# A decoder step on eight cores: cached attention values weighed and added by GpSimd, with TensorE summing over the partitions

## Chip, cores and metric

The kernel runs on all 8 cores of one Trainium2 chip, the same program on each. The metric is device time in microseconds of the slowest core, as the median of several runs; less is better.

## The reference, cut to what matters

One step of a hybrid decoder layer: forgetting attention (4 heads of 128) beside a gated DeltaNet (4 heads of 128), an output projection and a squared-ReLU MLP, for a prompt of 1024 tokens and for 8 sample sequences with one new token each. The change concerns the attention of the sample token over its cached pages (8 pages of 128 rows a sequence, found by a page table):

```python
def fox_attend(q, k, v, dq, dk, q_pos, k_pos):
    s = jnp.einsum('bqhd,bkhd->bhqk', q, k).astype(jnp.float32) * (HD_A ** -0.5)
    bias = jnp.swapaxes(dq, 1, 2)[:, :, :, None] - jnp.swapaxes(dk, 1, 2)[:, :, None, :]
    ...
    p = jax.nn.softmax(s, axis=-1)
    return jnp.einsum('bhqk,bkhd->bqhd', p.astype(v.dtype), v)
...
def sample_layer(...):
    v_all = jnp.concatenate([cv[page_table].reshape(DB, P, H_A, HD_A).astype(v.dtype), v], axis=1)
    ...
    fo = fox_attend(q, k_all, v_all, d_all[:, P:], d_all, q_pos, k_pos)
```

What is wanted of the last line for a core's one sequence: for each head h, the sum over 1024 cached rows of p[h, row] * v[row, h, :], plus the new token's own term.

## The kernel before

Each core computes 128 prompt tokens and one sample token. Columns of activations are tokens, so most tiles hold features on the 128 partitions. It goes in stages:

1. Input projections, 29 blocks of 128 columns (to about 280 us), with smaller tasks of attention and DeltaNet woven in.
2. The DeltaNet stage, eight chunks of 128 tokens in five rounds (p = 0 to 4) of six steps (`stage` 0 to 5). The four matmul groups of a chunk's chain are `mt` (L1652, PE, copied by ScalarE to MT), `ks` (L1663, keys times state), `state` (L1674), and at the end `own_out` (L1681, L1683). VectorE makes new values VN (L1318) from `ks` and the new state ST (L1329) from `state`. `ks` of a chunk waits for the state before it, `state` for VN: that is the recurrence.
3. Output projection (`wo_tile`, L1689), MLP (L1752 up, L1757 down), final norm. The MLP's weights come by SP's queue into 29 buffers; those from the third on are asked for only when the last new values are there (`vn_ready`).

Small tasks are woven into the rounds by a table written out by hand, `AUX_G`, keyed by (round, step): on every engine a loop over rounds and steps does the chunk's own work and then the task of that step. All of these tasks use bank 7 of PSUM, and each waits until the one before it in the table was taken out of it (semaphore `aux_taken`). Each engine executes its queue strictly in order.

The attention of the sample token is a row of such tasks. The scores of the 8 pages lie in `pp` (128 rows, 8 pages, 4 heads), and after task psum `pp` holds the weights (semaphore `sp_ready`). GpSimd gathers the value pages by 8 indirect DMAs of 128x512 (L727), pages 0 to 5 into `vp_a`, 6 and 7 into `vp_b`; each waits for a step of the recurrence, the last for VN of chunk 4. Then

- task spv (L1522, step (3, 5)): TensorE multiplies `pp` of a page (128x4, the stationary operand) with the page (128x512), 8 matmuls into 4 rows of 512 in PSUM. Each float32 matmul is two passes of the array, and the trace counts passes. VectorE copies the 4 rows to `sample_rows` (L1231);
- task pt7 (L1487, step (4, 0)): a product for the prompt's own output, waits for that copy since it uses the same bank;
- task spc (L1526, step (4, 1)): 4 small matmuls turn head h's part of row h into a column, and VectorE adds the new token's own term and writes `mix` (L1235), from which the output projection reads.

```python
                if name == "spv":
                    pe.wait_ge(sp_ready, 1)
                    pe.wait_ge(vpage_in, 16 * NPG)
                    for j in range(NPG):
                        last = pe.matmul(PS[0:H, 7, :], pp[:, j, :], value_page(j), start=(j == 0), stop=(j == NPG - 1))
                if name == "spc":
                    pe.wait_ge(aux_taken, taken(("spv", 0)))
                    for h in range(H):
                        last = pe.matmul(PS[:, 7, h:h + 1], sample_rows[:, chunk(h)], ident[0:H, h:h + 1], start=True, stop=True)
```

GpSimd has nothing to do behind its last gather.

Of the kernel before, what the change touches and what calls it, by code (L numbers as in the profile page):

```python
# [12 lines left out]
P = 128  # L13
# [50 lines left out]
for _g in range(1, NG):  # L64
# [16 lines left out]
    (0, 0): ("av", 3), (0, 1): ("pv", 3), (0, 2): ("ot", 0), (0, 3): ("qb", 0), (0, 4): ("dec7", 0),  # L81
    (1, 0): ("bias", 0), (1, 1): ("pred", 0), (1, 2): ("outer", 0), (1, 3): ("qk7", 0), (1, 4): ("so", 0),
    (2, 2): ("mxt", 0), (2, 3): ("mall", 0), (2, 5): ("psum", 0),
    (3, 5): ("spv", 0), (4, 0): ("pt7", 0), (4, 1): ("spc", 0),
}
SCORES = [(0, 3), (0, 4), (0, 5), (1, 0), (1, 1), (1, 3), (1, 4), (1, 5)]
AUX_AT = {t: i for i, t in enumerate(list(AUX.values()) + list(AUX_G.values()))}
# [56 lines left out]
def hymba_share(nc, xT, prm_d, win, wo, wup, wdn, tab_d, cache_k, cache_v, cache_lf, conv_in, ssm_in,  # L144
# [8 lines left out]
    with ctx:  # L153

        def sem(name):
            return ctx.enter_context(nc.semaphore(name))

        def place(name, shape, at, dt=F32):
            return nc.alloc_sbuf_tensor_at(name, shape, dt, offset=SBUF0 + at)
# [122 lines left out]
        def pair(name):  # L282
# [12 lines left out]
        assert at + 4160 <= RING_A  # L295
        pages = place("pages", [P, NPG, MIX], RING_A)
        vp_a, vp_b = place("vp_a", [P, 6, MIX], RING_A + 16384), place("vp_b", [P, 2, MIX], ACT_AT + 24576)
        sample_rows = place("sample_rows", [H, MIX], QT_AT + 10400)


        h_t, a2_t = (place(t, [P, KT, NO], RING_A + 4160 * i) for i, t in enumerate(("h_t", "a2_t")))
# [47 lines left out]
            "y5_made", "y5_ready", "z5_made", "x5_ready", "y6_made", "y6_ready", "z6_made", "x6_ready"))  # L349
        mt_made, mt_ready, ks_made, vn_ready, s_made, s_ready = (sem(s) for s in (  # L350
            "mt_made", "mt_ready", "ks_made", "vn_ready", "s_made", "s_ready"))
        idx_ready, kpage_in, vpage_in, clf_in = sem("idx_ready"), sem("kpage_in"), sem("vpage_in"), sem("clf_in")
        dec7_ready, dec7_exp, qg_ready, prod_ready, score_ready = (sem(s) for s in (
            "dec7_ready", "dec7_exp", "qg_ready", "prod_ready", "score_ready"))
# [35 lines left out]
        def taken(task):  # L390

            return IN_67[task] + 1
# [239 lines left out]
        def _(pool):  # L632
# [89 lines left out]
            for j in range(NPG):  # L722
                if j % 2:
                    pool.wait_ge(vn_ready, j // 2 + 1)
                else:
                    pool.wait_ge(s_ready, j // 2 + 1)
                pool.indirect_dma_start(out=value_page(j), out_offset=None, in_=cache_v,  # L727
                                        in_offset=bass.IndirectOffsetOnAxis(ap=idx[:, j:j + 1], axis=0)).then_inc(vpage_in, 16)

        @block.scalar  # L730
        def _(act):
# [263 lines left out]
        def _(dve):  # L995
# [146 lines left out]
            def aux(name, i):  # L1142
# [85 lines left out]
                    link(dve.tensor_tensor(s1[:, SELFE, :], s1[:, SELFE, :], s1[:, INV, :], ALU.mult))  # L1228
                    dve.tensor_tensor(s1[:, T4, :], s1[:, SELFE, :], vO[:, :, SC], ALU.mult).then_inc(sp_ready, 1)
                if name == "spv":  # L1230
                    dve.tensor_copy(sample_rows[:, :], PS[0:H, 7, :]).then_inc(aux_taken, 1)  # L1231
                if name == "spc":
                    dve.wait_ge(sp_ready, 1)
                    dve.memset(mix[:, 0:H, SC + 1:NO], 0.0)
                    dve.tensor_tensor(mix[:, 0:H, SC], PS[:, 7, 0:H], s1[:, T4, :], ALU.add).then_inc(aux_taken, 1)  # L1235
                    dve.wait_ge(aux_taken, taken(("spc", 0)))

            def decayed(i):

# [161 lines left out]
        def _(pe):  # L1401
# [8 lines left out]
            def aux(name, i):  # L1410
# [105 lines left out]
                    pe.wait_ge(sj_ready, 1)  # L1516
                    last = pe.matmul(PS[:, 7, 0:H], ones[:, :], s1[:, SJ, :], start=True, stop=True)
                if name == "spv":
                    pe.wait_ge(sp_ready, 1)
                    pe.wait_ge(vpage_in, 16 * NPG)  # L1520
                    for j in range(NPG):
                        last = pe.matmul(PS[0:H, 7, :], pp[:, j, :], value_page(j), start=(j == 0), stop=(j == NPG - 1))  # L1522
                if name == "spc":
                    pe.wait_ge(aux_taken, taken(("spv", 0)))
                    for h in range(H):
                        last = pe.matmul(PS[:, 7, h:h + 1], sample_rows[:, chunk(h)], ident[0:H, h:h + 1], start=True, stop=True)  # L1526
                last.then_inc(aux_made, 1)

            def first_high(n, g):
# [163 lines left out]
            for p in range(NT // 2 + 1):  # L1693
                c0, more = 2 * p, p < NT // 2
                for stage in range(6):
                    if stage == 0 and more:
                        y5(c0)
                        y5(c0 + 1)
                    if stage == 1 and p:
                        mt(c0 - 1)  # L1700
                        ks(c0 - 2)
                    if stage == 2:
                        if more:
                            z5(c0)
                            z5(c0 + 1)
                        if p:
                            state(c0 - 2)
                    if stage == 3:
                        if more:
                            y6(c0)  # L1710
                            y6(c0 + 1)
                        if p:
                            ks(c0 - 1)
                    if stage == 4:
                        if more:
                            z6(c0)
                            z6(c0 + 1)
                        else:
                            pe.wait_ge(vn_ready, NT - 1)
                            own_out(NT - 1)  # L1720
                        if p:
                            state(c0 - 1)
                    if stage == 5 and more:
                        mt(c0)
                    if (p, stage) in AUX_G:
                        aux(*AUX_G[p, stage])
                    if not more and stage == 3:

                        pe.wait_ge(x6_ready, NT)
                        pe.wait_ge(wo_in, 16 * KT)  # L1730
                        pe.wait_ge(aux_taken, taken(("spc", 0)))
                        for t in range(2):
                            wo_tile(t, 0, H)

# [169 lines left out]
```

## Time and profile before

| what | value |
|---|---|
| median of 3 runs | 508.76 us (508.48 to 510.16) |
| the profiled execution | 509.55 us |
| its span, core 4, the slowest | 507.8 us |
| spans of the cores | 495.2 to 507.8 us |
| TensorE busy (matmul) | 479.4 us, 94% |
| VectorE, ScalarE, GpSimd busy | 213.8, 153.7, 61.4 us |
| HBM traffic | mean 156 GB/s |

The time of an execution is that of its slowest core with a little around it, here 1.7 us. Times of a row count from the start of that core's span. A row of the timeline merges neighbouring instructions of one line. TensorE's weight loads (PEld) run beside its matmuls (PE).

### The profile page before, as it was taken

How to read it: one execution, taken by the hardware profiler on the slowest of the kernel's cores; microseconds unless marked ns; L12 is line 12 of the kernel's file. 1: busy time of each engine (PE TensorE's matmuls, PEld its weight loads, DVE VectorE, ACT ScalarE, POOL GpSimd, SP SyncE). 2: the span in 40 equal slices, each digit the busy share in tenths (PEclk: the TensorE clock that was granted, in tenths of full speed). 3: DMA queues.
4: the chain of work that ended last, by engine and by line, in shares of the span. 5: the costliest groups of instructions: out<-in, count | busy, mean ns of one | idle time of the engine just before them, and what ended most of it. 6: DMA issues, size and time to landing. Idle time of an engine off the chain costs nothing.

```text
span 507.8 us, 8513 instructions; the slowest of 8 cores (495.2 to 507.8 us)
## 1 busy us (share of the span) xinstructions
PE 479.4 (94%) x3564; PEld 457.4 (90%) x3564; DVE 213.8 (42%) x475; ACT 153.7 (30%) x344; POOL 61.4 (12%) x62
## 2 busy tenths in 40 slices
PE   0999999999989999999999989989899999999996
PEld 0689999999989999999999889985699999999996
DVE  1796875664742089394303274743322000000003
ACT  2964644634563522031210341443011000000001
POOL 4001100000001881111024101220000000000000
PEclk9999999999989999999999986999899999999999
DMA  8704833101682731100717842893099999997001
GB/s 223 240 4 166 276 80 93 49 1 43 170 286 85 171 121 43 41 2 14 157 39 209 271 125 63 271 261 134 1 294 311 346 334 325 335 329 317 1 2 42
DMA packets 57192, 79.64 MB, mean 157 GB/s; under 512 B 15922, under 2 KB 41666, under 8 KB 56770
## 3 DMA queue, kind: packets, MB, share of 16 engines
q1 hardware_dynamic: 55618, 74.89, 47.4%
q0 software_dynamic: 1536, 4.21, 3.0%
q8 instruction: 28, 0.46, 0.4%
q14 instruction: 10, 0.08, 0.1%
HBM read 70.13 MB, written 8.97 MB: 156 GB/s over the span
## 4 chain that ended last, share of the span: by engine, by line
PE 89%; DMA 4%; DVE 2%; issue 2%; ACT 1%; SPq 0%; DVEq 0%; ACTq 0%
PE PS L1752 11%; PE PS L1757 11%; PE PS L1588 11%; PE PS L1593 11%; PE PS L1589 11%; PE PS L1541 3%; PE PS L1689 3%; DMA lt_d<-lt_t 2%; PE PS L1580 2%; PE PS L1443 2%; DMA x_all<-xT 2%; PE PS L1623 2%; PE PS L1652 2%; PE PS L1614 2%; PE PS L1674 2%
## 5 line engine op out<-in xcount | busy, mean ns | idle before, releaser
L1588 PE MATMUL PS<-act_hi,hi_a 128*128 128x342 f32 x360 | 116.0, 326 | 0.0
L1589 PE MATMUL PS<-act_lo,hi_a 128*128 128x342 f32 x360 | 113.5, 320 | 0.0
L1588 PEld LDWEIGHTS PS<-act_hi,hi_a 128*128 128x128 f32 x360 | 68.0, 189 | 0.2
L1589 PEld LDWEIGHTS PS<-act_lo,hi_a 128*128 128x128 f32 x360 | 68.0, 189 | 0.1
L1593 PE MATMUL PS<-act_hi,lo_a 128*128 128x342 f32 x360 | 64.2, 320 | 0.0
L1752 PE MATMUL PS<-a_t,raw_c 128*128 128x130 f32 x512 | 59.1, 275 | 0.0
L1757 PE MATMUL PS<-u_t,raw_c 128*128 128x130 f32 x512 | 58.8, 275 | 0.0
L1593 PEld LDWEIGHTS PS<-act_hi,lo_a 128*128 128x128 f32 x360 | 58.3, 189 | 0.0
L1752 PEld LDWEIGHTS PS<-a_t,raw_c 128*128 128x128 f32 x512 | 58.2, 190 | 0.0
L1757 PEld LDWEIGHTS PS<-u_t,raw_c 128*128 128x128 f32 x512 | 58.0, 191 | 0.0
L1387 DVE SCALAR_TENSOR_TENSOR z_t<-PS,rs_t 128x390 f32<-128x390 f32 (+1 forms) x11 | 6.1, 553 | 100.8 <-PE PS L1752 93.8
L455 POOL TENSOR_TENSOR lo_a<-raw_a,hi_a 128x1024 fp32r<-128x1024 f32 x8 | 19.1, 2386 | 166.9 <-ACT hi_a L753 166.9
L989 ACT ACTIVATE u_t<-z_t 128x390 f32<-128x390 f32 (+1 forms) x11 | 5.7, 521 | 94.6 <-DVE z_t L1387 94.6
L753 ACT ACTIVATE hi_a<-raw_a 128x1024 fp32r<-128x1024 f32 x16 | 16.9, 1059 | 28.1 <-PE PS L1593 26.9
L1063 DVE TENSOR_TENSOR cb<-PS,rsb 128x342 f32<-128x342 f32 (+1 forms) x28 | 12.8, 479 | 25.5 <-PE PS L1593 21.8
L1541 PE MATMUL PS<-act_hi,hi_a 128*32 128x342 f32 (+1 forms) x48 | 10.3, 361 | 14.0 <-ACT act_hi L758 14.0
L1541 PEld LDWEIGHTS PS<-act_hi,hi_a 128*32 128x32 f32 (+1 forms) x48 | 7.3, 172 | 15.8 <-issue 13.5
L1121 DVE SCALAR_TENSOR_TENSOR acc<-cb,prm,acc 128x1024 f32<-128x1024 f32 x16 | 20.5, 1284 | 0.4
L744 ACT ACT_TABLE_LOAD x13 | 16.7, 1283 | 1.0 <-PEq L1882 0.8
L847 ACT ACTIVATE sc<-PS,arow 128x1024 f32<-128x1024 f32 x4 | 4.5, 1119 | 40.6 <-DVE arow L1180 24.7
L1013 DVE SCALAR_TENSOR_TENSOR act_lo<-x_all,prm,act_hi 128x342 fp32r<-128x342 f32 x24 | 11.9, 570 | 10.4 <-ACT act_hi L758 10.4
L1689 PE MATMUL PS<-mix,wo_t 128*128 128x130 f32 x128 | 15.8, 286 | 0.0
(314 smaller groups left out, 707.8 us busy)
## 6 DMA issues: line engine op xcount, KB each, us to landing
raw_c<-wup SPq DMA_DIRECT2D x32, 512.0 KB, 18.6
raw_c<-wdn SPq DMA_DIRECT2D x32, 512.0 KB, 18.4
raw_a<-win SPq DMA_DIRECT2D x19, 512.0 KB, 5.6
x_all<-xT SPq DMA_DIRECT2D x3, 1368.0 KB, 15.1
wo_t<-wo SPq DMA_DIRECT2D x8, 512.0 KB
ahead_b<-win SPq DMA_DIRECT2D x6, 512.0 KB, 9.6
kn_d<-nat SPq DMA_DIRECT2D x4, 512.0 KB, 4.2
bv_d<-nat SPq DMA_DIRECT2D x4, 512.0 KB, 5.5
```

Source lines behind the costliest of these rows:

```text
L455: eng.tensor_tensor(lo, raw, hi.bitcast(F32), ALU.subtract).then_inc(w_lo_done, 1)
L744: act.preload_act_table_set(name)
L753: act.activation(hi, raw, ACT.Copy).then_inc(w_hi_done, 1)
L1063: ins = dve.tensor_tensor(cb[:, m % 2, 3 + a:3 + a + w], src, f, ALU.mult)
L1121: link(dve.scalar_tensor_tensor(out[:, 0:w], c[:, f + i:SEQ + i], col(PR_CONV + CW * j + i), out[:, 0:w], ALU.mult, ALU.add))
L1541: pe.matmul(PS[0:m, bank(n, g), 0:G3], w[:, k, 0:m], act_hi[:, g, k], start=(w is hi and k == 0), stop=False)
L1588: pe.matmul(out, hi[:, k, :], act_hi[:, g, k], start=(k == 0), stop=False)
L1589: pe.matmul(out, hi[:, k, :], act_lo[:, g, k], start=False, stop=False)
L1593: last = pe.matmul(out, lo[:, k, :], act_hi[:, g, k], start=False, stop=(k == KT - 1))
L1689: last = pe.matmul(PS[:, 1 + t // 3, NO * (t % 3):NO * (t % 3 + 1)], wo_t[k][:, chunk(t)], mix[:, k, :], start=(t % 3 == 0 and k == 0), st ...
L1752: return pe.matmul(PS[:, g % 3, NO * i:NO * (i + 1)], w[:, chunk(k)], a2_t[:, k, :], start=(i == 0 and k == 0), stop=(k == KT - 1), skip_g ...
L1757: return pe.matmul(PS[:, 4 + t // 3, NO * (t % 3):NO * (t % 3 + 1)], w[:, chunk(t)], u_t[f // TRI % 4][:, f % TRI, :], start=(f == 0 and t ...
```

## The change

Task spc is gone, and task spv is another one, at step (4, 2) instead of (3, 5), behind pt7. GpSimd, behind its last gather, waits for the weights and for all eight pages, multiplies each page in place by its weights (each of the four numbers of a row spread over 128 columns), adds pages 3 to 5 onto 0 to 2, and then pages 6 and 7 onto 0 and 1. TensorE waits for that (`pv_added`) and sums the three pages that are left over the partitions: for each head three matmuls with 128 columns of a page as the stationary operand and a column of ones as the moving one, straight into the column that spc made before. VectorE adds the own term to it as before.

```diff
-    (3, 5): ("spv", 0), (4, 0): ("pt7", 0), (4, 1): ("spc", 0),
+    (4, 0): ("pt7", 0), (4, 2): ("spv", 0),
...
-        sample_rows = place("sample_rows", [H, MIX], QT_AT + 10400)
...
+        pv_made, pv_added = sem("pv_made"), sem("pv_added")
...
+            pool.wait_ge(sp_ready, 1)
+            pool.wait_ge(vpage_in, 16 * NPG)
+            for j in range(NPG):
+                v = value_page(j).rearrange("p (h d) -> p h d", h=H)
+                last = pool.tensor_tensor(v, v, per_head(pp[:, j, :]), ALU.mult)
+            last.then_inc(pv_made, 1)
+            pool.wait_ge(pv_made, 1)
+            pool.tensor_tensor(vp_a[:, 0:3, :], vp_a[:, 0:3, :], vp_a[:, 3:6, :], ALU.add).then_inc(pv_added, 1)
+            pool.wait_ge(pv_added, 1)
+            pool.tensor_tensor(vp_a[:, 0:2, :], vp_a[:, 0:2, :], vp_b[:, :, :], ALU.add).then_inc(pv_added, 1)
...
                 if name == "spv":
-                    dve.tensor_copy(sample_rows[:, :], PS[0:H, 7, :]).then_inc(aux_taken, 1)
-                if name == "spc":
                     dve.wait_ge(sp_ready, 1)
                     dve.memset(mix[:, 0:H, SC + 1:NO], 0.0)
                     dve.tensor_tensor(mix[:, 0:H, SC], PS[:, 7, 0:H], s1[:, T4, :], ALU.add).then_inc(aux_taken, 1)
-                    dve.wait_ge(aux_taken, taken(("spc", 0)))
+                    dve.wait_ge(aux_taken, taken(("spv", 0)))
...
                 if name == "spv":
-                    pe.wait_ge(sp_ready, 1)
-                    pe.wait_ge(vpage_in, 16 * NPG)
-                    for j in range(NPG):
-                        last = pe.matmul(PS[0:H, 7, :], pp[:, j, :], value_page(j), start=(j == 0), stop=(j == NPG - 1))
-                if name == "spc":
-                    pe.wait_ge(aux_taken, taken(("spv", 0)))
+                    pe.wait_ge(pv_added, 2)
                     for h in range(H):
-                        last = pe.matmul(PS[:, 7, h:h + 1], sample_rows[:, chunk(h)], ident[0:H, h:h + 1], start=True, stop=True)
+                        for j in range(3):
+                            last = pe.matmul(PS[:, 7, h:h + 1], vp_a[:, j, h * P:(h + 1) * P], ones[:, 0:1], start=(j == 0), stop=(j == 2))
...
-                        pe.wait_ge(aux_taken, taken(("spc", 0)))
+                        pe.wait_ge(aux_taken, taken(("spv", 0)))
```

The order of TensorE's queue at the seam of rounds 3 and 4, before (L1652 is `mt`, L1522 spv, L1487 pt7, L1663 `ks`, L1526 spc, L1674 `state`, L1689 the output projection):

```order
L1652 MATMUL PS<-KG_153,X_95 128x128 x4
L1522 MATMUL PS<-vp_a,pp 4x512 x6
L1522 MATMUL PS<-vp_b,pp 4x512 x2
L1487 MATMUL PS<-QKT,X_95 128x128 x4
L1652 MATMUL PS<-KG_154,X_95 128x128 x4
L1663 MATMUL PS<-ST,ckT 128x128 x4
L1526 MATMUL PS<-ident,sample_rows 128x1 x4
L1674 MATMUL PS<-VN_157,MT_155 128x128 x4
L1663 MATMUL PS<-ST,ckT 128x128 x4
L1689 MATMUL PS<-mix,wo_t_134 128x130
```

and now, at the same place, where the line numbers are five higher, those of pt7 and spv nine higher:

```order
L1657 MATMUL PS<-KG_153,X_95 128x128 x4
L1496 MATMUL PS<-QKT,X_95 128x128 x4
L1657 MATMUL PS<-KG_154,X_95 128x128 x4
L1668 MATMUL PS<-ST,ckT 128x128 x4
L1679 MATMUL PS<-VN_157,MT_155 128x128 x4
L1531 MATMUL PS<-ones,vp_a 128x1 x12
L1668 MATMUL PS<-ST,ckT 128x128 x4
L1694 MATMUL PS<-mix,wo_t_134 128x130
```

The matmuls on the value pages have gone from the end of round 3 to behind the `state` of chunk 6, ahead of the `ks` of chunk 7.

The end of GpSimd's queue now, with what each waits for, behind the first six gathers:

```order
L727 DMA vp_b<-cache_v,idx 128x512 [waits s_ready]
L727 DMA vp_b<-cache_v,idx 128x512 [waits vn_ready]
L734 TENSOR_TENSOR vp_a<-vp_a,pp 128x512 [waits vpage_in,sp_ready]
L734 TENSOR_TENSOR vp_a<-vp_a,pp 128x512 x5
L734 TENSOR_TENSOR vp_b<-vp_b,pp 128x512 x2
L737 TENSOR_TENSOR vp_a<-vp_a 128x1536 [waits pv_made]
L739 TENSOR_TENSOR vp_a<-vp_a,vp_b 128x1024 [waits pv_added]
```

Ten operations stand where the queue ended before, the first behind a wait for all eight pages.

## Rows read from the trace of the kernel before

**Rows 1.** The page: matmul and other busy time, and granted clock in 40 slices.

```profile
PE 479.4 (94%) x3564; PEld 457.4 (90%) x3564; DVE 213.8 (42%) x475; ACT 153.7 (30%) x344; POOL 61.4 (12%) x62
...
PEclk9999999999989999999999986999899999999999
```

**Rows 2.** The list of cores: span and mean granted clock.

```profile
core 0: 497.0 us, clock 1.000
...
core 4: 507.8 us, clock 0.980
```

**Rows 3.** Timeline of core 4, 349 to 358 us: start, duration, engine, line, count, idle before.

```profile
349.90 5.31 PE L1522 MATMUL PS<-vp_a,pp 128*4 128x512 f32 x12
...
350.50 1.27 ACT L932 ACTIVATE KG<-kn_g,kgs 128x128 f32<-128x128 f32 x4
...
355.05 1.88 PE L1522 MATMUL PS<-vp_b,pp 128*4 128x512 f32 x4
...
356.97 0.68 DVE L1231 COPY sample_rows<-PS 4x512 f32<-4x512 f32 x1 [7.46 <-PE PS L1522]
...
357.70 1.16 PE L1487 MATMUL PS<-QKT,X 128*128 128x128 f32 x8 [0.77 <-DVE sample_rows L1231]
```

**Rows 4.** Timeline of core 4, 358 to 370 us.

```profile
358.70 1.06 PE L1652 MATMUL PS<-KG,X 128*128 128x128 f32 x8
...
360.58 1.05 PE L1526 MATMUL PS<-ident,sample_rows 4*128 4x1 f32 x8
...
361.91 1.13 PE L1674 MATMUL PS<-VN,MT 128*128 128x128 f32 x8 [0.29 <-issue]
363.14 1.12 DVE L1329 SCALAR_TENSOR_TENSOR ST<-ST,el,PS 128x128 f32<-128x128 f32 x4 [1.24 <-issue]
...
364.31 1.82 PE L1663 MATMUL PS<-ST,ckT 128*128 128x128 f32 x8 [1.27 <-DVE ST L1329]
...
365.93 2.98 PE L1689 MATMUL PS<-mix,wo_t 128*128 128x130 f32 x16
...
368.74 1.05 PE L1681 MATMUL PS<-QG,ST 128*128 128x128 f32 x8
```

**Rows 5.** GpSimd's operations by line and shape: busy us, mean ns, idle before.

```profile
L455 POOL TENSOR_TENSOR lo_a<-raw_a,hi_a 128x1024 fp32r<-128x1024 f32 x8 | 19.1, 2386 | 166.9 <-ACT hi_a L753 166.9
...
L665 POOL CAST hi_a<-raw_a 128x1024 fp32r<-128x1024 f32 x1 | 1.0, 1037 | 2.9 <-DMA raw_a<-win 2.9
```

**Rows 6.** DMA queues, 346.5 to 347.5 us: the gather queue's packets, MB, share.

```profile
q0 software_dynamic: 9, 0.02, 4.3%
```

**Rows 7.** Timeline of core 4: one-column passes, and passes at the low clock.

```profile
302.22 0.95 PE L1503 MATMUL PS<-ckT,SS 128*128 128x1 f32 x8
...
310.53 1.92 PE L1506 MATMUL PS<-ident,s 128*128 128x128 f32 x8
```

**Rows 8.** Stretches of core 4: length, busy PE, PEld, DVE, ACT, POOL, PEclk, DMA, GB/s.

```profile
305.00:315.00 10.00, 10.00 (x65) 9.46 (x65) 3.31 (x8) 1.61 (x6) 0.95 (x1) 0.58 0.22 59
...
364.00:368.00 4.00, 3.69 (x18) 3.69 (x19) 1.38 (x6) 0.00 (x0) 0.00 (x0) 0.58 0.03 4
```

**Rows 9.** Timeline of core 4, TensorE, behind the wait at the start.

```profile
16.43 2.48 PE L1541 MATMUL PS<-act_hi,lo_a 128*32 128x342 f32 x8
...
24.27 1.42 PE L1541 MATMUL PS<-act_hi,hi_a 128*32 128x342 f32 x8
```

**Rows 10.** Timeline of core 4: VectorE beside GpSimd's subtractions.

```profile
208.00 2.40 POOL L455 TENSOR_TENSOR lo_a<-raw_a,hi_a 128x1024 fp32r<-128x1024 f32 x1 [8.99 <-ACT hi_a L753]
...
209.13 1.34 DVE L1077 TENSOR_TENSOR kTh<-PS,rs_late 128x342 f32<-128x342 f32 x3
...
224.75 0.34 DVE L1131 TENSOR_TENSOR Xb<-Xb,Tb 128x175 f32<-128x175 f32 x1
...
225.24 2.44 POOL L455 TENSOR_TENSOR lo_a<-raw_a,hi_a 128x1024 fp32r<-128x1024 f32 x1 [14.84 <-ACT hi_a L753]
...
225.48 2.39 DVE L1131 TENSOR_TENSOR Xb<-Xb,Tb 128x156 f32<-128x156 f32 x1
```

## The prediction

> **What bounds the kernel now.** The page's busy times come first: TensorE is at work for 94% of the span and GpSimd for 12% [rows 1], so time on TensorE's path is dear and GpSimd's is nearly free. That is an average. The line of clock tenths under it shows the clock below nine tenths, the 12th slice apart, in the 24th, 25th and 29th of the 40 (292 to 317 and 355 to 368 us), which is where the DeltaNet rounds lie. The list of cores [rows 2] shows that the kernel's time is that of one core: core 4 needs 507.8 us, core 0, which saw no low clock before its last 2 us, 497.0. All durations below are core 4's, whose execution took 509.55 us (1.7 us outside the span), 0.8 over the median of 508.76.
>
> The timeline of the place of the change [rows 3] shows TensorE weighing the cached values from 349.90 to 356.93 (16 passes, two for each of 8 matmuls), VectorE copying the 4x512 result, and only then the next matmuls of the stage at 357.70. The second timeline [rows 4] shows what hangs on them, a chain: `ks` (key state) of chunk 6, its new values, `state` at 361.91, the new state at 363.14, the last key state at 364.31, two output tiles at 365.93, own output at 368.74. Everything behind is TensorE without a gap: the projections and the MLP, whose weight transfers wait for the same chain (the last new values). A shift of that chain shifts the end by as much.
>
> **What goes.** 16 passes and the copy's wait: 357.70 - 349.90 = 7.8 us. Not all of it is won. The matmul for the last chunk's MT at 358.70 also needs the scaled keys that ScalarE ends at 350.50 + 1.27 = 351.77 [rows 3]; before that there is 1 us for pt7. So it starts at about 351.9, and the chain moves ahead by 6.8 us. The small product spc (1.05 us) [rows 4] ran while VectorE made new values and was no part of the chain. The state update of 361.91 then ends at 356.2 instead of 363.0, and the new state is there at 357.5 instead of 364.3. **With nothing added the kernel would gain 6.8 us.**
>
> **What comes, on GpSimd.** Eight multiplications of 512 elements, one addition of 1536 and one of 1024: 8 x 512 + 1536 + 1024 = 6656 elements a partition. The nearest rows are GpSimd's own two-input operations on float32 of 1024 elements, 2386 ns each, 2.33 ns an element [rows 5]: 15.5 us, and 0.3 us for the three waits. Bounds: the multiplications read four numbers a page over and over, and if that second operand cost nothing, the one-input row of 1.04 us for 1024 would hold for them, 0.52 us each: 4.2 + 6.0 + 0.3 = 10.5 us. Dearer than 2.33 ns is bounded by the worst case under the rivals. I take 15.8, since these too are two-input operations on float32.
>
> They start when the weights are made (sp_ready, in the round before) and all eight pages are in. GpSimd waits for the whole set before its first multiplication. The traffic of the gather queue is in its last 9 packets in the microsecond up to 347.5 [rows 6], so the start is at 347.3, and no later than 349.90, when TensorE used the pages without waiting. **The sums are ready at 347.3 + 15.8 = 363.1.** In the new order TensorE comes to spv behind the state update, at 356.2, and the wait for pv_added stands ahead of the last key state on its queue. So it idles 6.9 us: the time won is waited away, on GpSimd. Behind it on TensorE's queue are the last key state, two output tiles and own output; VectorE stands in its own wait for spv ahead of the last new values, SP's queue in its wait for those.
>
> **What comes, on TensorE.** 12 matmuls, 24 passes of 128x128 weights and one column. Passes of that kind took 0.95 us for 8 at full clock, and 8 passes with 128x128 weights took 1.92 at the low one [rows 7]: 2.9 or 5.5 us. At full clock a pass costs the same with 1 column as with 128, so I take the low-clock row as it is. Of the 7 us before, only the copy to sample_rows and the old spc go besides.
>
> **The clock.** Rows show that this stage stands on the edge: the granted clock was 0.58 from 305 to 315 and again from 364 to 368, which mixes the levels 1.2 and 2.4 GHz [rows 8], and the second time TensorE had behind it only short bursts with gaps of 1.2 us. A long gap stands in one place alone, the start: after 13.5 us without work, the same 8 passes took 2.48 us at 16.43 and 1.42 at 24.27 [rows 9]. A gap of 6.9 us lies nearer to that than any other in the trace, so I expect 1.2 GHz when spv begins, 5.4 us for it (some of it shorter), and half rate or a mix for the key state and output tiles behind. These paid for a mix already: from 364.31 to 368.74 is 4.4 us, where the same passes at full clock need 2.7 (8 of 1.0, 16 of 1.9, less overlap). I leave the 4.4 as it is.
>
> The Trainium skill (TensorE: Matmul & The Clock Gate, Part 1) says that the throttled state is the default and that activity releases it. The start of this trace agrees (2.48 against 1.42 us); by that rule the sum is the one below, and without it the first rival's.
>
> **The sum.** spv runs from 363.1 to 368.5; the last key state starts there, where it started at 364.31: +4.2 us. The transfers of MLP weights and the projections move with it. Nothing ahead of 349.9 changes, so core 4 stays the likely slowest. 509.55 + 4.2 = 513.8 for the execution shown, **508.76 + 4.2 = 513.0 us** for the median.
>
> **The shared port.** GpSimd's long run lies beside VectorE's new values and new state. The trace shows a block: a VectorE addition with both inputs in SBUF took 2.39 us against 0.34 for one of 175 elements, larger than it, when it met GpSimd's subtraction; three with one input in PSUM took 1.34 together, 0.45 each, inside another [rows 10]. The chain's VectorE operations all read one input from PSUM, so I add nothing. The Trainium skill (SBUF — State Buffer, "SBUF: two separate sides") has the pair of ports as an exclusive lock, taken by a VectorE operation with two SBUF inputs against a GpSimd one that reads SBUF; the 2.39 us agrees, and by that rule the sum is unchanged too.
>
> **Rivals.**
> *The clock holds.* spv takes 2.9 us, the key state starts at 366.0, and the low clock of 364 to 368 may go, since nothing but its gaps is known to bring it: 4.4 us back to 2.7, +1.7 - 1.7 = 0, 508.8 us. For it: TensorE is dense until 350. Against: the start, and a dip after gaps of a fifth the length. Chance 0.10.
> *GpSimd is quick (the other side).* Place: the wait ahead of spv. If the broadcast operand is nearly free the sums are ready at 347.3 + 10.5 = 357.8, TensorE waits 1.6 us, spv ends at 360.7, and the key state starts 3.6 us earlier: 505.2 us. The decision lies at 361.4 at full clock (363.1 - 1.7), so GpSimd would have to need under 14.1 us, 2.1 ns an element. Against: the eight two-input operations of 1024 elements average 2386 ns [rows 5]. Chance 0.07.
> *The low clock lasts.* Single columns may not wake the clock; then key state, tiles and own output are all at half rate: 2 x 2.7 instead of 4.4, and 1 to 2 us more behind: +4.2 + 1 + 1.5 = +6.7, 515.5 us. For it: the granted clock of 305 to 315 was 0.58 with TensorE busy for all 10 us [rows 8]. Chance 0.18.
> *VectorE and GpSimd block each other after all*, PSUM input or not. Eight VectorE operations of 0.28 us lie in GpSimd's run, and each would hold it off: +2.2, 515.2 us. VectorE's own delay (each of eight behind an operation of 1.2 us) would bring the new state to about 365, still hidden behind spv. Chance 0.05.
> The forecast has 0.60.
>
> **Numbers.** The measurement tells 0.3% (1.5 us) from no change. Faster is the quick GpSimd, 0.07, rounded up to 0.08 for luck in the clock; same is the clock that holds, 0.10, and the lower edge of the forecast (GpSimd 1 us quicker, part of spv back at full clock), 0.04 together 0.14; slower 0.78. The range leaves out the quick GpSimd and the tail of the lasting clock: from 509.0 to 516.5.
>
> **What would show it.** GpSimd's first multiplication at 347 to 348 on a core with this pace, each 1.2 us, the last addition ending 15 to 16 us later; TensorE idle some 7 us ahead of the spv matmuls, released by GpSimd; a low clock from there on on nearly all cores, also those that had none; 24 passes in 3 to 5.5 us; the last key state 4 us later than before against the passes ahead of 349.9. It is wrong if TensorE waits under 3 us, if the spv passes run at full clock, or if another core with other dips sets the end.

## The result, and the profile after the change

The changed kernel is slower. Over 14 executions of each on one chip the ratio of its time to that of the kernel before is **1.0075, 95% interval 1.0043 to 1.0108**: on the 508.26 us of before beside it that is +3.8 us, between +2.2 and +5.5, so about 512.1. The plain medians are 513.23 and 508.26 us. Five of the 14 executions of the changed kernel had two cores of one die at a lower mean clock and took over 530 us; all ratios here leave such executions out on either side. The profiled execution took 512.99 us, its slowest core, core 5, has a span of 511.3.

The page's busy times and line of clock tenths, against [rows 1]: GpSimd rises from 61.4 to 75.3 us, which is the new work, and TensorE falls from 479.4 to 475.3. The 29th slice of the granted clock, where the change sits, falls from 8 to 5.

```profile
PE 475.3 (93%) x3564; PEld 458.8 (90%) x3564; DVE 210.2 (41%) x474; ACT 153.4 (30%) x344; POOL 75.3 (15%) x72
...
PEclk9999999999999999999999977999599999999999
```

The timeline of core 5 of the changed kernel around the place (start, duration, engine, line, count, idle before and its releaser) answers to [rows 3, 4]:

```profile
340.85 0.94 POOL L727 DMA_INDIRECT vp_b<-cache_v,idx  x1 [5.64 <-DVE VN L1327]
...
348.14 6.03 POOL L734 TENSOR_TENSOR vp_a<-vp_a,pp 128x512 f32<-128x512 f32 x6 [6.35 <-DMA vp_b<-cache_v,idx]
348.80 1.13 PE L1657 MATMUL PS<-KG,X 128*128 128x128 f32 x8 [0.50 <-issue]
...
351.82 1.13 PE L1657 MATMUL PS<-KG,X 128*128 128x128 f32 x8 [1.00 <-ACT KG L943]
...
353.88 1.13 DVE L1327 SCALAR_TENSOR_TENSOR VN<-PS,eN,bv_g 128x128 f32<-128x128 f32 x4 [4.42 <-PE PS L1668]
...
355.11 1.13 PE L1679 MATMUL PS<-VN,MT 128*128 128x128 f32 x8 [1.26 <-issue]
...
356.24 3.42 POOL L737 TENSOR_TENSOR vp_a<-vp_a 128x1536 f32<-128x1536 f32 x1
356.28 1.12 DVE L1338 SCALAR_TENSOR_TENSOR ST<-ST,el,PS 128x128 f32<-128x128 f32 x4 [1.27 <-PE PS L1679]
...
359.74 2.34 POOL L739 TENSOR_TENSOR vp_a<-vp_a,vp_b 128x1024 f32<-128x1024 f32 x1
...
362.22 5.25 PE L1531 MATMUL PS<-ones,vp_a 128*128 128x1 f32 x24 [5.98 <-POOL vp_a L739]
...
367.33 2.05 PE L1668 MATMUL PS<-ST,ckT 128*128 128x128 f32 x8
...
369.18 3.14 PE L1694 MATMUL PS<-mix,wo_t 128*128 128x130 f32 x16
...
372.16 1.05 PE L1686 MATMUL PS<-QG,ST 128*128 128x128 f32 x8
```

Two cores can be laid side by side here. Core 5 of this run comes to the MT matmul of chunk 6 at 348.80; core 4 of before came there at 348.84. From that mark on, the chain is first **ahead** of before: its state update starts at 355.11, not 361.91, its new state at 356.28, not 363.14. Then TensorE waits 5.98 us for GpSimd's second addition and spends 5.25 us on 24 passes of one column, and the last key state starts at 367.33, not 364.31. Own output starts at 372.16, not 368.74: +3.4 us. The span is 511.3 against 507.8: +3.5 us.

The stretches of the same core (length, busy PE, PEld, DVE, ACT, POOL, granted clock, DMA share, GB/s), against [rows 8]:

```profile
349.00:356.00 7.00, 4.74 (x40) 4.41 (x39) 1.59 (x6) 2.84 (x7) 7.00 (x8) 1.00 0.00 0
356.00:362.00 6.00, 0.24 (x3) 0.05 (x1) 1.12 (x4) 0.00 (x0) 5.84 (x3) 0.66 0.00 0
362.00:368.00 6.00, 5.78 (x27) 5.81 (x28) 0.16 (x2) 0.00 (x0) 0.07 (x1) 0.50 0.01 3
368.00:372.00 4.00, 4.00 (x22) 4.00 (x22) 1.13 (x4) 0.00 (x0) 0.00 (x0) 0.55 0.00 0
372.00:376.00 4.00, 4.00 (x38) 4.00 (x38) 1.66 (x5) 0.64 (x1) 0.00 (x0) 1.00 0.96 254
```

The clock falls inside the wait and is at its lower level, 1.2 GHz, for all of the spv passes and nearly all of the key state and output tiles behind them, though TensorE is busy for 5.78 of 6 and 4 of 4 us. It is back by 372, with the dense own output. This is on every core: the mean granted clock from 340 to 375 us is 0.76 or 0.80 on all eight, where before four cores had 1.00, two 0.95 and two 0.90.

### The profile page after: what moved, and what is told of

It is laid out like the page before. It is cut to its first block, busy times and chain, and to the rows that moved or that the text cites. A ratio compares the mean times of both kernels' runs of the same rounds, so it can differ in the third digit from the quotient of the medians.

```text
span 511.3 us, 8523 instructions; the slowest of 8 cores (501.9 to 511.3 us)
## 1 busy us (share of the span) xinstructions
PE 475.3 (93%) x3564; PEld 458.8 (90%) x3564; DVE 210.2 (41%) x474; ACT 153.4 (30%) x344; POOL 75.3 (15%) x72
## 3 DMA queue, kind: packets, MB, share of 16 engines
q0 software_dynamic: 1536, 4.21, 3.0%
## 4 chain that ended last, share of the span: by engine, by line
PE 86%; DMA 6%; POOL 2%; DVE 2%; issue 2%; ACT 1%; POOLq 0%; SPq 0%; DVEq 0%; ACTq 0%
PE PS L1757 11%; PE PS L1762 11%; PE PS L1593 11%; PE PS L1598 11%; PE PS L1594 11%; PE PS L1546 3%; PE PS L1694 3%; DMA lt_d<-lt_t 2%; PE PS L1585 2%; DMA x_all<-xT 2%; PE PS L1452 2%; PE PS L1619 2%; PE PS L1555 1%; PE PS L1481 1%; DMA vp_b<-cache_v,idx 1%
## 5 line engine op out<-in xcount | busy, mean ns | idle before, releaser
L764 ACT ACTIVATE hi_a<-raw_a 128x1024 fp32r<-128x1024 f32 x16 | 16.9, 1058 | 28.7 <-PE PS L1598 27.7
L1074 DVE TENSOR_TENSOR cb<-PS,rsb 128x342 f32<-128x342 f32 (+1 forms) x28 | 12.8, 478 | 25.5 <-PE PS L1598 21.8
L1546 PEld LDWEIGHTS PS<-act_hi,hi_a 128*32 128x32 f32 (+1 forms) x48 | 7.1, 167 | 16.5 <-issue 14.1
## 6 DMA issues: line engine op xcount, KB each, us to landing
raw_c<-wup SPq DMA_DIRECT2D x32, 512.0 KB, 18.3
raw_c<-wdn SPq DMA_DIRECT2D x32, 512.0 KB, 18.2
x_all<-xT SPq DMA_DIRECT2D x3, 1368.0 KB, 15.2
```

The costliest lines, as they stand in the source:

```text
L764: act.activation(hi, raw, ACT.Copy).then_inc(w_hi_done, 1)
L1074: ins = dve.tensor_tensor(cb[:, m % 2, 3 + a:3 + a + w], src, f, ALU.mult)
L1546: pe.matmul(PS[0:m, bank(n, g), 0:G3], w[:, k, 0:m], act_hi[:, g, k], start=(w is hi and k == 0), stop=False)
```

## Experiments

Since the cores reach this place at different times (338 to 349 us), every event below is told in us **from the start of the MT matmul of chunk 6 on its own core**. A range is over the eight cores of the profiled execution (for e2_warm over cores 0 to 5; its cores 6 and 7 are told apart below). "Sums" is the end of GpSimd's last addition, "spv" when its passes start and how long they last, "key" the last key state, "own" the own output, "MLP" the first MLP matmul, "clock" the mean granted clock from 340 to 375 us. The ratio is to the kernel before on the same chip; the difference in us is the ratio less one, on about 508.8 us. Runs e1 to e4 share one chip, e5 to e7 another.

| kernel | sums | spv, lasts | key | own | MLP | clock | ratio (95%) | us |
|---|---|---|---|---|---|---|---|---|
| before | | 1.1, 7.0 | 15.5 | 18.3 to 20.8 | 34.3 to 37.3 | 0.90 to 1.00 | | |
| after | 12.4 to 15.6 | 12.5 to 15.8, 5.3 | 17.6 to 20.9 | 22.3 to 26.2 | 38.4 to 42.3 | 0.76 to 0.80 | 1.0075 (1.0043 to 1.0108) | +3.8 |
| e1_split | 7.0 | 7.3, 2.7 to 4.4 | 9.9 to 11.5 | 14.3 to 15.9 | 30.4 to 32.0 | 0.90 to 0.95 | 0.9891 (0.9841 to 0.9942) | -5.5 |
| e2_warm | 12.6 to 14.8 | 13.3 to 14.8, 2.7 to 3.8 | 15.9 to 17.8 | 20.3 to 22.9 | 36.4 to 39.0 | 0.90 to 0.95 | 1.0045 (1.0006 to 1.0084) | +2.3 |
| e3_wide | 12.8 to 15.2 | 13.0 to 15.3, 4.8 to 5.5 | 18.2 to 20.6 | 20.8 to 23.4 | 36.9 to 39.5 | 0.85 to 0.90 | 1.0025 (0.9981 to 1.0070) | +1.3 |
| e4_order | | 7.4, 7.0 | 14.3 | 18.7 | 34.8 | 1.00 | 0.9959 (0.9928 to 0.9990) | -2.1 |
| e5_late | 13.0 to 14.8 | 13.8 to 16.4, 2.7 to 3.2 | 8.7 | 11.0 to 12.0 | 33.8 to 37.6 | 0.80 to 0.95 | 1.0006 (0.9975 to 1.0036) | +0.3 |
| e6_split_wide | 7.0 | 7.3, 2.8 | 10.0 | 12.6 | 28.7 | 1.00 | 0.9808 (0.9763 to 0.9852) | -9.8 |
| e7_split_one | 9.6 to 9.7 | 9.8, 1.0 to 1.8 | 10.7 to 11.5 | 15.1 to 16.6 | 31.2 to 32.8 | 0.90 to 0.95 | 0.9893 (0.9862 to 0.9924) | -5.4 |

The theory on record: TensorE waits for GpSimd's sums, and the wait brings the low clock that makes spv cost 5.4 us. Its rivals: the wait costs nothing beside the low clock; the low clock comes from the single-column passes and not from the wait; the new place of spv in the order is what costs.

**e1_split: the wait taken away.** On the changed kernel; GpSimd starts on the first six pages when they are in, and weighs the last two behind its first addition. The same arithmetic, the same order on TensorE.

```diff
-                ...).then_inc(vpage_in, 16)
+                ...).then_inc(vpage_in if j < 6 else vlast_in, 16)
...
-            pool.wait_ge(vpage_in, 16 * NPG)
+            pool.wait_ge(vpage_in, 16 * 6)
...
+            weigh(0, 6)
             pool.wait_ge(pv_made, 1)
             pool.tensor_tensor(vp_a[:, 0:3, :], vp_a[:, 0:3, :], vp_a[:, 3:6, :], ALU.add).then_inc(pv_added, 1)
+            pool.wait_ge(vlast_in, 32)
+            weigh(6, NPG)
+            pool.wait_ge(pv_made, 2)
             pool.wait_ge(pv_added, 1)
```

> Edit to the changed kernel: GpSimd weighs pages 0 to 5 as soon as these six are in, adds 3 to 5 onto 0 to 2, and only then waits for pages 6 and 7; the work is the same. Theory (wait): the loss is TensorE's wait for GpSimd and the low clock that follows it. GpSimd starts behind its last gather, about 7 us before the last page lands, and ends about 6 us earlier, at about 355.5 on a core where TensorE comes to spv at 356.2. So no wait, spv at full clock in 2.9 us (1.3 of it in the gap before the last key state), last key state 13 to 13.5 us... counted from the matmul for MT of chunk 6, against 15.5 before and 18.5 in the changed kernel: 10.5 to 11.5 us. Time 4.5 to 7 us under the kernel before, about 502 to 504 (ratio 0.987 to 0.991). Rival (order or small matmuls): if 24 passes of one column or their place are the cost, whatever GpSimd does, the time stays at the changed kernel's, ratio 1.004 to 1.011. Rival (clock falls anyway since the dense weighing is gone): spv 5.3 us, ratio 0.993 to 0.998.

The timeline of core 3 of e1_split:

```profile
340.87 0.94 POOL L727 DMA_INDIRECT vp_b<-cache_v,idx  x1 [5.65 <-DVE VN L1334]
341.83 6.02 POOL L736 TENSOR_TENSOR vp_a<-vp_a,pp 128x512 f32<-128x512 f32 x6
...
348.81 1.13 PE L1664 MATMUL PS<-KG,X 128*128 128x128 f32 x8 [0.49 <-issue]
...
353.45 2.35 POOL L746 TENSOR_TENSOR vp_a<-vp_a,vp_b 128x1024 f32<-128x1024 f32 x1
...
356.09 3.45 PE L1538 MATMUL PS<-ones,vp_a 128*128 128x1 f32 x24
...
359.40 2.05 PE L1675 MATMUL PS<-ST,ckT 128*128 128x128 f32 x8
```

Two stretches of the same core (columns as above):

```profile
355.00:360.00 5.00, 4.87 (x35) 4.91 (x36) 1.30 (x7) 0.00 (x0) 0.79 (x1) 0.79 0.01 3
360.00:365.00 5.00, 5.00 (x26) 5.00 (x26) 1.13 (x4) 0.00 (x0) 0.00 (x0) 0.53 0.00 0
```

GpSimd's first multiplication comes 6.98 us ahead of the mark on all eight cores, right behind its issue of the last gather and without idle time. Its last addition ends at 7.0, and spv follows the state update without idle time. So the first six pages and the weights are in by then: the wait was for the last of eight gathers. The kernel falls from 1.0075 to 0.9891 of before, some 9 us, of which 5.2 to 8.5 is the earlier start of spv (from 12.5 to 15.8 down to 7.3); the rest lies behind that start, where the clock is low for less long. But the clock still falls, inside spv or right behind it, **on all eight cores, with no wait for GpSimd ahead of it** (mean 0.90 to 0.95). The ratio is as expected; the spv passes at full clock are not, and that part of the theory does not hold as it was put.

**e2_warm: the wait kept, the clock held up to its end.** On the changed kernel; seven matmuls of 512 columns whose result nothing reads, in TensorE's idle time.

```diff
                 if name == "spv":
+                    for f in range(7):
+                        pe.matmul(PS[:, 0, :], ckT[:, 0, chunk(0)], ckT[:, 0, 0:512], start=True, stop=True)
                     pe.wait_ge(pv_added, 2)
```

> Edit to the changed kernel: ahead of its wait for GpSimd TensorE does 7 matmuls of 128x512 float32 (14 passes, about 6 us) into a bank that nobody reads, so the wait is as long but TensorE is busy through it. Nothing is left out of the result. Theory (wait and clock, two terms): GpSimd is ready at the same time, so the wait's own part stays, while spv runs at full clock, 2.9 us instead of 5.25, and from the last key state to own output 2.7 to 3.5 us instead of 4.8. Last key state 16 to 16.5 us behind the matmul for MT of chunk 6 (18.5 in the changed kernel, 15.5 before), time 3.5 to 5 us under the changed kernel: ratio to before 0.996 to 1.001. Rival (the wait is all, the clock would have fallen anyway): spv stays at 5.2 us and the ratio at 1.006 or above.

The timeline of core 5 of e2_warm:

```profile
351.17 6.17 PE L1529 MATMUL PS<-ckT 128*128 128x512 f32 x14
...
358.49 2.84 PE L1533 MATMUL PS<-ones,vp_a 128*128 128x1 f32 x24 [1.15 <-POOL vp_a L739]
...
361.19 1.26 PE L1670 MATMUL PS<-ST,ckT 128*128 128x128 f32 x8
362.25 3.52 PE L1696 MATMUL PS<-mix,wo_t 128*128 128x130 f32 x16
365.60 1.05 PE L1688 MATMUL PS<-QG,ST 128*128 128x128 f32 x8
```

and that of core 6:

```profile
358.55 2.84 PE L1533 MATMUL PS<-ones,vp_a 128*128 128x1 f32 x24 [0.33 <-POOL vp_a L739]
...
362.22 1.96 PE L1696 MATMUL PS<-mix,wo_t 128*128 128x130 f32 x16
```

The spv passes take 2.84 us on four of cores 0 to 5 (2.73 and 3.77 on the other two), which is the full-clock figure, where they took 5.25 on every core of the changed kernel. So the doubling of that term is the clock that the wait brings, 2.4 us. The total missed the expectation: 1.0045, not 1.001 or less. On cores 0 to 5 the low clock was put off, not avoided. It comes behind spv (on core 0 inside it), and on core 5 the 16 passes of the output tiles take 3.52 us; at full clock they take 1.96 (e6_split_wide below). Key state to own output takes 4.0 to 5.1 us there, little less than the 4.3 to 5.3 of the changed kernel. On cores 6 and 7 it does not come: their granted clock is 1.00 up to 370 us, key state to own output takes 2.8 us, and own output starts at 19.3 and 18.7. From 375 us to the end these two have a granted clock of 0.81, so their later times say nothing on this stretch. Why the clock held on them is not shown.

**e3_wide: the same passes with 128 columns.** On the changed kernel; each pass streams 128 equal columns of ones instead of one, VectorE reads the first.

```diff
-                            last = pe.matmul(PS[:, 7, h:h + 1], vp_a[:, j, h * P:(h + 1) * P], ones[:, 0:1], ...)
+                            last = pe.matmul(heads(7)[:, h, :], vp_a[:, j, h * P:(h + 1) * P], ones[:, :], ...)
```

> Edit to the changed kernel: the 12 matmuls of spv stream all 128 columns of the ones instead of one, VectorE reads the first column of each head. Same number of passes and the same result. Theory (single columns do not wake the clock, so it stays low through spv and behind): the low clock that begins in the wait ends 3 to 7 us earlier, during or right behind spv; own output 20 to 22 us behind the matmul for MT of chunk 6 against 23.4; time 1.5 to 3 us under the changed kernel, ratio 0.999 to 1.004. Rival (the length of the low clock comes from the wait alone): same low clock of about 13.7 us, same times, ratio 1.006 to 1.009.

The timeline of core 0 of e3_wide:

```profile
360.22 5.20 PE L1531 MATMUL PS<-ones,vp_a 128*128 128x128 f32 x24 [5.67 <-POOL vp_a L739]
365.26 1.06 PE L1668 MATMUL PS<-ST,ckT 128*128 128x128 f32 x8
366.15 1.96 PE L1694 MATMUL PS<-mix,wo_t 128*128 128x130 f32 x16
```

spv itself is as dear as with one column (4.8 to 5.5 us against 5.3), at the low clock that the wait leaves. But the clock is back by its end or soon behind it: key state 1.06 us and output tiles 1.96 on core 0, where core 5 of the changed kernel has 2.05 and 3.14. From the sums' end to own output it is 7.4 to 8.3 us instead of 9.5 to 10.6. So the length of the low stretch hangs on the columns, while here it begins in the wait in both kernels. In the total the interval still holds 1, and overlaps that of the changed kernel.

**e4_order: the new place alone.** On the kernel before; TensorE weighs the values as it did, but behind the last state update.

```diff
-    (3, 5): ("spv", 0), (4, 0): ("pt7", 0), (4, 1): ("spc", 0),
+    (4, 0): ("pt7", 0), (4, 2): ("spv", 0), (4, 3): ("spc", 0),
```

> Edit to the kernel before: only the order. TensorE weighs the pages as before (8 matmuls of 512 columns), but behind pt7 and the state update of chunk 6, where the changed kernel has its spv, and the small product behind the last key state. GpSimd does nothing new. Theory (wait): the order alone costs nothing: the 7 us of weighing move behind the state update and fill the gap of 1.3 us ahead of the last key state. Last key state 14.2 to 14.8 us behind the matmul for MT of chunk 6 (15.5 before), ratio 0.996 to 1.001. Rival (order): if the place is what costs, ratio above 1.004.

The timeline of core 3 of e4_order:

```profile
353.51 5.31 PE L1522 MATMUL PS<-vp_a,pp 128*4 128x512 f32 x12
...
360.47 1.16 PE L1663 MATMUL PS<-ST,ckT 128*128 128x128 f32 x8
363.03 2.03 PE L1689 MATMUL PS<-mix,wo_t 128*128 128x130 f32 x16 [0.42 <-DVE mix L1235]
```

The last key state comes at 14.3 against 15.5, with spv covering VectorE's new state. The eight cores all keep a granted clock of 1.00: the 16 long passes, with 4 weight columns and 512 streamed ones, now fill the gap of 1.27 us ahead of the last key state. The kernel gains 0.4% (0.1 to 0.7%). So the new order, with the old weighing in it, is not what costs.

**e5_late: the wait moved behind the chain.** On the changed kernel; spv and its wait stand behind own output and the last state update, its result in another bank, the output tiles' block one stage later.

```diff
-    (4, 0): ("pt7", 0), (4, 2): ("spv", 0),
+    (4, 0): ("pt7", 0), (4, 4): ("spv", 0),
...
-                            last = pe.matmul(PS[:, 7, h:h + 1], ...)
+                            last = pe.matmul(PS[:, 0, h:h + 1], ...)
...
-                pe.wait_ge(aux_taken, len(IN_67))
+                pe.wait_ge(aux_taken, taken(("pt7", 0)))
...
-                    if not more and stage == 3:
+                    if not more and stage == 4:
```

> Edit to the changed kernel: GpSimd's work and its start are unchanged; spv moves from ahead of the last key state to behind own output and the last state update, into bank 0, and the output tiles that need its result move behind it. Theory (wait): the last key state no longer stands behind the wait: it starts about 8.7 us behind the matmul for MT of chunk 6 (15.5 before, 18.5 in the changed kernel), own output at 11 to 12, the wait for GpSimd shrinks from about 6 us to 0 to 3; the first MLP matmul 32 to 35 us behind (34.3 to 35.9 before, 39.4 in the changed kernel). Ratio to before 0.989 to 1.000. Rival (contention: GpSimd's run slows VectorE's or TensorE's chain beside it): the chain's VectorE operations take over 1.3 us for four and the ratio stays above 1.002.

The timeline of core 4 of e5_late:

```profile
358.20 1.65 PE L1668 MATMUL PS<-ST,ckT 128*128 128x128 f32 x8 [1.22 <-DVE ST L1338]
...
361.06 2.08 PE L1686 MATMUL PS<-QG,ST 128*128 128x128 f32 x8 [1.22 <-DVE VN L1327]
...
365.96 2.74 PE L1531 MATMUL PS<-ones,vp_a 128*128 128x1 f32 x24
...
369.05 5.41 PE L1694 MATMUL PS<-mix,wo_t 128*128 128x130 f32 x32 [0.35 <-DVE mix L1244]
```

The last key state starts at 8.7 and own output at 11.0 to 12.0, the earliest of all kernels here, and still the total is that of before: the lower part of what was expected did not come. The chain's two steps now wait 1.2 us each for VectorE with nothing to fill them, the clock falls there (key state 1.65 us, own output 2.08), all 32 output passes are left for the end, and the MLP starts at 33.8 to 37.6, as before. How much of the loss is clock and how much the gaps was not taken apart. The rival on record, that GpSimd's run slows VectorE's chain beside it, finds nothing: VectorE's four new values and four new states take 1.12 to 1.13 us here too.

**e6_split_wide: e1_split and e3_wide together.** No wait, and 128 columns.

```diff
-            pool.wait_ge(vpage_in, 16 * NPG)
+            pool.wait_ge(vpage_in, 16 * 6)
...
-                            last = pe.matmul(PS[:, 7, h:h + 1], ..., ones[:, 0:1], ...)
+                            last = pe.matmul(heads(7)[:, h, :], ..., ones[:, :], ...)
```

> e1_split and e3_wide together: GpSimd starts with six pages, TensorE's 12 matmuls stream 128 columns. Theory (single columns do not wake the clock): without the wait the low clock shrinks from the 3.4 to 6.8 us of e1_split to 0 to 3.4 us, spv takes 2.9 to 3.5 us, own output 12.5 to 14.5 us behind the matmul for MT of chunk 6 (14.2 to 15.8 in e1_split), ratio 0.985 to 0.990. Rival (the gaps bring the low clock whatever the columns): as e1_split, 0.989 to 0.992.

The timeline of core 0 of e6_split_wide:

```profile
354.34 2.84 PE L1538 MATMUL PS<-ones,vp_a 128*128 128x128 f32 x24
...
357.02 1.06 PE L1675 MATMUL PS<-ST,ckT 128*128 128x128 f32 x8
357.91 1.96 PE L1701 MATMUL PS<-mix,wo_t 128*128 128x130 f32 x16
359.70 1.05 PE L1693 MATMUL PS<-QG,ST 128*128 128x128 f32 x8
```

A stretch of the same core (columns as above):

```profile
354.00:360.00 6.00, 6.00 (x56) 6.00 (x55) 2.40 (x10) 0.00 (x0) 0.03 (x1) 1.00 0.00 0
```

This is the best version, 1.9% under the kernel before (1.5 to 2.4%), more than the 1.0 to 1.5% that were expected; its interval just overlaps that of e1_split. The MLP starts 5.6 to 8.5 us earlier than before, and the 9.8 us of the total (7.5 to 12.1) are not resolved more finely. Its only difference to e1_split, beside the chip, is the columns, and it decides that question: **no core shows a low clock in the stretch, where all eight did**, spv takes 2.8 us instead of 2.7 to 4.4, and key state to own output 2.7 instead of 4.4 to 5.3. All eight cores agree to 0.01 us from the mark to the MLP. That the chip makes the difference is unlikely: e7_split_one below, on the same chip as this run but with one column, has the low clock on all eight cores, though behind a wait of 2.3 us.

**e7_split_one: fewer passes for more GpSimd work.** e1_split with two more additions of 512 elements, so that TensorE sums one page in 8 passes.

```diff
+            pool.wait_ge(pv_added, 2)
+            pool.tensor_tensor(vp_a[:, 0, :], vp_a[:, 0, :], vp_a[:, 1, :], ALU.add).then_inc(pv_added, 1)
+            pool.wait_ge(pv_added, 3)
+            pool.tensor_tensor(vp_a[:, 0, :], vp_a[:, 0, :], vp_a[:, 2, :], ALU.add).then_inc(pv_added, 1)
...
-                    pe.wait_ge(pv_added, 2)
+                    pe.wait_ge(pv_added, 4)
```

> e1_split with two more additions of 512 on GpSimd, so that TensorE sums one page (4 matmuls, 8 passes) and not three. GpSimd's sum is ready about 2.4 us later, about 9.5 us behind the matmul for MT of chunk 6, TensorE comes at 7.4: it waits 2 us, then spends 1 us (full clock) to 2 us instead of 2.9 to 4.5. Theory (the path is GpSimd's end plus the passes): last key state 10.6 to 11.7 us behind, against 9.9 to 11.5 in e1_split: ratio 0.988 to 0.993, no gain over e1_split. Rival (the number of passes counts most): 1 to 2 us faster than e1_split.

The timeline of core 1 of e7_split_one:

```profile
354.81 1.26 POOL L750 TENSOR_TENSOR vp_a<-vp_a 128x512 f32<-128x512 f32 x1
...
356.21 1.02 PE L1541 MATMUL PS<-ones,vp_a 128*128 128x1 f32 x8 [2.33 <-POOL vp_a L750]
```

TensorE saves 16 passes and waits 2.33 us for two additions of 1.26 us. The total is that of e1_split (0.9893 and 0.9891). Saving sixteen passes of TensorE, 1.8 us at full clock, is worth no more than the 2.7 us of GpSimd that it costs on the same chain. The clock falls here too, on all eight cores (mean 0.90 to 0.95).

## Why the prediction came out as it did

The direction, the total and the chain of wait and low clock were right, but terms of the sum were off by 0.15 to 1.9 us and partly cancel, and that 512.1 came so near to 513.0 is in part luck.

- **What goes.** 6.8 us on the path, new state at 357.5. It started at 356.28 and took 1.12, so it was there at 357.4. The gain was real and complete at that point, 6.8 us, and e6_split_wide keeps it: own output at 12.6 from the mark against 18.3 to 20.8 of before.
- **When GpSimd starts.** Taken at 347.3, it was 348.14. Over the eight cores it was between 1.58 us ahead of the MT mark and 1.69 behind. The last gather is issued 7.95 us ahead of the mark on all eight, since it waits for new values of the chain; what varies is how long GpSimd then idles until the page has landed, 5.4 to 8.7 us. A prediction from one core saw only one of these.
- **GpSimd's duration: the term that was mis-sized.** 15.8 us was taken, 13.9 was measured (348.14 to 362.08). The additions cost what [rows 5] said, or little less: 3.42 for 1536 elements and 2.34 for 1024, 2.2 and 2.3 ns an element. The multiplications, with a weight read over and over, took 1.04 us for 512, 2.0 ns an element and not 2.33 ns, with all else the same kind of operation. The truth lay between the two bounds, nearer the upper. The text put the point from which the change wins at 14.1 us, that is sums by 361.4 and spv at full clock. GpSimd was 0.2 us under that, but it began late, so the sums came at 362.1, and spv did not run at full clock. So the quick GpSimd did not come about.
- **The wait.** 6.9 us foreseen, 5.98 measured, released by GpSimd.
- **spv.** 5.4 us foreseen at the low clock, 5.25 measured. Three times the 1.92 us of its row would be 5.8; the text went down to 5.5 and 5.4 without a reason, and this came out closer by luck. e2_warm shows that the clock is what doubles the term: 2.84 with the wait's time filled. The Trainium skill (TensorE: Matmul & The Clock Gate, Part 1) says that activity releases the throttled state. The trace agrees in that the wait ended at 1.2 GHz and the clock was back with the dense own output. The spv passes of one column did not bring it back while they ran (granted clock 0.50 from 362 to 368), and those of 128 columns did by their end or soon behind it (e3_wide).
- **The likeness to the start.** The forecast took the low clock from 2.48 us at 16.43 against 1.42 at 24.27. The granted clock of that stretch, on core 4 of before, does not show one:

```profile
16.00:24.00 8.00, 8.00 (x42) 6.61 (x41) 6.01 (x12) 8.00 (x11) 0.00 (x0) 1.00 0.73 251
```

  So this step rested on durations alone, and the same holds for its sentence that the start agrees with the Trainium skill. For the wait itself the granted clock is there: 0.66 from 356 to 362 and 0.50 behind.
- **The last key state.** +4.2 us foreseen, +3.0 measured (367.33 against 364.31): 0.8 later at the start, 1.9 shorter on GpSimd, 0.15 shorter in spv.
- **Behind it.** The 4.4 us to own output were left as they were; they were 4.8. The rival that the low clock lasts, at 5.4 and 1 to 2 us more, was half right: the clock was low for nearly all of both steps but back for the rest. So own output was 3.4 us later and the span 3.5, and the measured ratio gives 3.8, between 2.2 and 5.5.
- **Rivals that fell.** VectorE and GpSimd do not block each other here: VectorE's new values took 1.13 us for four beside GpSimd's multiplications and the new state 1.12 beside its addition, against 1.12 in [rows 4]. The rival that the clock holds fell too: the granted clock went down on all eight cores.
- **The slowest core** was core 5, not core 4. It had the same low stretches from 295 to 315 us as core 4 had before (granted clock 0.66, 0.84, 0.50 and 0.64 in steps of 5 us, against 0.66, 0.82, 0.50 and 0.66), and so the same pace. What decides is the pattern, not the number of the core.
- **What the theory lacked.** The wait was given as the cause of the low clock. It is one of two. With the wait gone (e1_split) the clock still fell on all eight cores, and it stayed up with 128 columns (e6_split_wide) or with the old dense weighing in the same place (e4_order). So in this place the dense weighing on TensorE keeps the clock up as a side effect, and the one-column passes do not; in its old place it did so on four cores of eight.

In one sum, for core 5 from the mark to own output: 12.65 us is what the change gives with its sums in time and a full clock (e6_split_wide). spv started 6.14 us later than there (13.42 against 7.28), and from its start to own output took 9.94 us against 5.37, so 4.57 more, for the same number of passes at a lower clock. 12.65 + 6.14 + 4.57 = 23.36, against 19.90 of core 4 before. **It gained 7.2 us, and gave back 6.1 in the wait and 4.6 to the clock.**

## What to carry to other kernels

Work that moves to an idle engine is free only if it ends before the busy engine comes for it. Ask what its first instruction waits for, and let it start on the inputs that are already there: splitting one wait for eight pages into six and two turned a loss of 3.8 us into a gain of 5.5. When long matmuls are replaced by a few passes with one column, look at the granted clock of the stretch behind them as well as at the busy time; more columns can be free where, as here, a pass takes as long with one column as with 128.

## What the hardware showed beside this

- **One column or 128, the pass costs the same, but not the clock.** At full clock 24 passes with 128x128 weights took 2.84 us with one column (e2_warm) and 2.84 with 128 (e6_split_wide). At the low clock they took 5.25 with one column, and 4.8 to 5.5 with 128, some of these in a clock that came back (e3_wide). With one column the granted clock fell during them or right behind on all eight cores of e1_split, with 128 on none (e6_split_wide).
- **A low clock without a wait.** In e1_split TensorE was busy for all 5 us from 360 to 365 on core 3 and 4.87 of the 5 before, and the granted clock of these stretches was 0.53 and 0.79. High busy time does not by itself mean a full clock.
- **GpSimd's price hangs on the operand.** A float32 multiplication of 512 elements with a repeated operand took 1.04 us, 2.0 ns an element; additions of two full operands took 1.26 us for 512 elements, 2.34 for 1024 and 3.42 for 1536.
- **The last gather takes a varying time to land.** Over the eight cores of the changed kernel it is issued 7.95 us ahead of TensorE's mark on every one, but GpSimd idled 5.4 to 8.7 us behind the issue until it had landed, and its first multiplication lay within 3.3 us of spread. With the last two pages taken later (e1_split) it lay within 0.01. Core 5 idled 6.35 us in its timeline above; this is core 1:

```profile
332.80 0.95 POOL L727 DMA_INDIRECT vp_b<-cache_v,idx  x1 [5.66 <-DVE VN L1327]
342.44 6.03 POOL L734 TENSOR_TENSOR vp_a<-vp_a,pp 128x512 f32<-128x512 f32 x6 [8.70 <-DMA vp_b<-cache_v,idx]
```
